# A hybrid SSD and gMLP layer on eight cores: decay exponents from rows of cumulated sums instead of TensorE products, in a new order of steps

**Profiler page.** How to read it: one execution, slowest core, us unless ns; L and a number is a source line. 1 busy time by engine, 2 the same in 40 slices (tenths; PEclk the granted TensorE clock), 3 DMA queues, 4 the chain that set the end, 5 groups by cost and what they waited for, 6 DMA issues and landing times.

```text
span 1460.2 us, 32455 instructions; the slowest of 8 cores (1400.3 to 1460.2 us)
## 1 busy us (share of the span) xinstructions
PE 1305.0 (89%) x11138; PEld 939.1 (64%) x11138; DVE 956.0 (65%) x1946; ACT 831.7 (57%) x1443; POOL 675.3 (46%) x499
## 2 busy tenths in 40 slices
...
DMA packets 71497, 136.41 MB, mean 93 GB/s; under 512 B 9213, under 2 KB 44039, under 8 KB 71327
## 3 DMA queue, kind: packets, MB, share of 16 engines
...
## 4 chain that ended last, share of the span: by engine, by line
PE 74%; issue 6%; ACT 6%; DVE 5%; POOL 4%; DMA 3%; SPq 1%; ACTq 0%; DVEq 0%; POOLq 0%
PE psX L1078 19%; PE psG L1036 16%; PE psO L1279 14%; PE psO L1102 7%; POOL xs L879 2%; DMA wx<-w_in 2%; PE psG L1244 2%; PE psQ L1254 2%; PE psG L1049 2%; DVE acc L1624 2%; PE psG L1152 2%; ACT xs L1333 1%; PE psQ L1263 1%; ACT hT L1360 1%; PE psO L1004 1%
## 5 line engine op out<-in xcount | busy, mean ns | idle before, releaser
L1624 DVE SCALAR_TENSOR_TENSOR acc<-psX,smallc,acc 128x256 f32<-128x256 f32 (+1 forms) x1056 | 436.8, 473 | 153.4 <-ACT acc L1387 151.1
L1078 PE MATMUL psX<-hT,wx 128*128 128x259 bf16 (+1 forms) x2816 | 349.2, 278 | 11.5 <-DVE acc L1624 9.5
L1078 PEld LDWEIGHTS psX<-hT,wx 128*128 128x128 bf16 x2816 | 270.7, 99 | 69.6 <-issue 15.1
L1387 ACT ACTIVATE acc<-psX,smallc 128x256 f32<-128x256 f32 (+1 forms) x352 | 193.6, 562 | 156.5 <-PE psX L1078 155.5
L971 POOL TENSOR_TENSOR EW<-EW,mCBT 128x1024 bf16<-128x1024 bf16 x58 | 122.7, 2126 | 108.3 <-ACT EW L1523 108.2
L864 POOL TENSOR_TENSOR small<-small,smallc 128x2 f32<-128x2 f32 (+1 forms) x33 | 23.0, 697 | 286.8 <-DVE small L1564 286.8
L1036 PE MATMUL psG<-hM,wg 128*128 128x256 bf16 (+1 forms) x960 | 115.9, 276 | 11.5 <-ACT hT L1360 4.9
L1409 ACT ACTIVATE bufA<-acc 128x512 bf16<-128x512 f32 (+1 forms) x132 | 80.4, 623 | 78.3 <-DVE acc L1624 77.4
L1036 PE MATMUL psG<-hM,wu 128*128 128x256 bf16 (+1 forms) x960 | 111.1, 269 | 12.7 <-ACT hT L1360 8.4
L879 POOL TENSOR_TENSOR xs<-xin,small 128x1024 bf16<-128x1024 f32 x63 | 118.0, 1893 | 2.9
L1036 PE MATMUL psG<-hT,wz 128*128 128x256 bf16 (+1 forms) x960 | 111.6, 274 | 2.7 <-ACT EW L1523 2.7
...
## 6 DMA issues: line engine op xcount, KB each, us to landing
...
```

What stands on the lines that cost most here:

```text
L1078: r = e.matmul(dst, lhsT=wx[:, kc, (2 * t + c) * 128:(2 * t + c + 1) * 128], rhs=hT[g % 2][:, kc, 4:132] if g == nf + nm else hT[g % 2][:, ...
L1387: e.activation(out=dst, in_=src, func=AF.Identity, scale=cw[:, i, 3:4], bias=cb[:, i:i + 1]).then_inc(acc_full, 1)
L1624: op = e.scalar_tensor_tensor(out=dst, in0=src, scalar=cw[:, i, k:k + 1], in1=dst, op0=ALU.mult, op1=ALU.add)
```

**Old kernel.**

| what | before |
|---|---|
| timed, median (lowest to highest) | 1519.37 us (1457.9 to 1622.52) |
| profiled execution, slowest core (core 5, a tail core) | span 1460.2 us |
| profiled execution, all cores | 1400.3 to 1460.2 us |
| PE busy | 1305.0 us (89%) |
| DVE busy | 956.0 us (65%) |
| ACT busy | 831.7 us (57%) |
| POOL busy | 675.3 us (46%) |
| chain that ended last | PE 74%, issue 6%, ACT 6%, DVE 5%, POOL 4%, DMA 3% |

**Computes.**

```python
dt = jax.nn.softplus(dt_raw + dt_bias)
a = -jnp.exp(a_log)
a_cum = jnp.cumsum(dts * a, axis=2)                       # within a chunk, per head
seg = a_cum[:, :, :, None] - a_cum[:, :, None, :]
decay = jnp.exp(jnp.where(mask, seg, -inf))               # lower triangle
cb = jnp.einsum('bclgn,bcsgn->bclsg', cs, bs)
w_ls = cb[..., None] * decay * dts[:, :, None]
y_diag = jnp.einsum('bclsgr,bcsgrp->bclgrp', w_ls, xs)
...
y = y_diag + y_off + d_skip * xs;  ssd_out = y * silu(z)
gmlp_out = silu(gt) * u * (w_s LN(v) + b_s)
out = x + gate * rms_norm(concat([ssd_out, gmlp_out]) @ w_out)
```

**Change tried.** Before, the exponents of a chunk came from TensorE: GpSimd made M2 = dA times the mask (two multiplications per chunk), and four products of a 128x128 mask with a 128x512 slice of M2 gave the sums between two positions for 16 heads. Now `cu` in part 1 also computes the cumulated sums with the heads on partitions; ScalarE copies them to AR, and a DMA stores them to memory (`acr_scr`). In part 2 a DMA (`rl`) reads the 16 rows of a chunk into all 128 partitions (R, two buffers of 1 MB), and `sb` on GpSimd subtracts the own position's sum (AC) from each head's row and takes the minimum with 0, in sixteen instructions of 128x128. ScalarE then takes the exponential from R in SBUF, two instructions per chunk. The upper triangle is still zeroed by the masked C B product. M2 and its steps are gone; the decode states SH now lie in the memory of the weights wx and are loaded after the last projection that reads these. All orders of steps are new, with a list of its own for head and tail cores.

```diff
-BESIDE = """
-ev.F.0.0 me.-1.0 g.0.0 ge.0.0 sl.-1.4 mx.-1.1 ev.F.0.1 hc.0 tf.-1.0 xb.0.0 me.-1.1 tf.-1.1 xd.-1.0 tb.-1 xa.0.0 tp.0.0
-sl.0.0 v.0.0 xb.0.1 bt.-1 ms.-1 hd.-1 dt.0 xd.-1.1 vs.0.0 xa.0.1 sq.F.1 tp.0.1 dq.0 sl.0.1 u.0.0 xb.0.2 vn.0.0 ue.0.0
...
+ORDERS = {"head": {}, "tail": {}}
+
+ORDERS["tail"]["START"] = """
+xb.0.0 rv.F.1 xa.0.0 xa.0.1 tp.0.0 xb.0.1 sq.F.1 sl.0.0 xs.F.1 dt.0 dq.0 tp.0.1 dp.0 xb.0.2 cu.0 ce.0 tr.F.1.0 xa.0.2
+ev.F.1.0 tp.0.2 xb.0.3 sl.0.1 ws.0.0 ev.F.1.1 sl.0.2 tr.F.1.1 xa.0.3 tp.0.3 ws.0.1 xb.0.4 xa.0.4 sl.0.3 tf.0.0 tp.0.4
...
+ORDERS["tail"]["BESIDE"] = """
+ev.F.0.0 me.-1.0 ev.F.0.1 sl.-1.4 g.0.0 ge.0.0 mx.-1.1 tf.-1.0 me.-1.1 xb.0.0 tf.-1.1 xa.0.0 xd.-1.0 tb.-1 sl.0.0
+v.0.0 xb.0.1 ms.-1 hd.-1 xd.-1.1 bt.-1 tp.0.0 dt.0 xa.0.1 sq.F.1 vs.0.0 u.0.0 tp.0.1 dq.0 sl.0.1 ue.0.0 xb.0.2 hc.0
...
-        part1(0)
-        part1(1)
-        for step in (("sq", "M", 0), ("rv", "M", 0), ("xs", "M", 0), ("tr", "M", 0, 0), ("ev", "M", 0, 0),
-                     ("tr", "M", 0, 1), ("ev", "M", 0, 1)):
-            add(True, *step)
+        for token in orders["START"]:
+            kind, rest = entry(token)
+            add(True, kind, *rest)
         for q in range((nf - 2) // 4):
             beside(2 + 4 * q, 3 * q)
         add(True, "sl", nf - 1, 4)
         add(True, "me", nm - 3, 0)
         add(True, "hl", 0)
         with_dt[nf] = nm - 2
-        part1(nf)
+        for token in orders["MID"]:
+            kind, rest = entry(token)
+            if kind in ("sq", "rv", "xs", "tr", "ev"):
+                add(True, kind, "M", nm - 2 + rest[1], *rest[2:])
+            elif kind in ("g", "ge", "u", "ue", "v", "vs", "vn", "mx", "me"):
...
-    add(True, "m2", 0, 0)
+    add(True, "rl", 0, 0)
+    add(True, "rl", 0, 1)
+    add(True, "sb", 0, 0, 0)
+    add(True, "sb", 0, 0, 1)
...
+    acr_d = nc.dram_tensor("acr_scr", [NMAX + 1, 32, 128], F32).ap()
...
-        DA = sb("DA", [128, NCH * 16], F32)
+        AC = sb("AC", [128, NCH * 16], F32)
...
+        AR = dtw[0:32, 1:3, :].rearrange("p a c -> p (a c)")
...
-        M2 = sb("M2", [128, 16, 128], BF16)
+        R = [sb("R%d" % i, [128, 16, 128], F32) for i in range(2)]
...
-        SH = [sb("SH%d" % i, [128, D], F32) for i in range(4)]
+        SH = [wx[:].rearrange("p k m -> p (k m)").bitcast(F32)[:, i * D:(i + 1) * D] for i in range(4)]
...
+                        e.wait_ge(d_ar, 16 * (nm + 1))
+                    elif step == ("xb", nf + nm, 5):
+                        e.wait_ge(x_full, 2 * N["xb"][step])
                         for sq in range(4):
-                            e.dma_start(out=SH[sq][:], in_=sssm_d[sq]).then_inc(d_sh, 16)
+                            e.dma_start(out=SH[sq], in_=sssm_d[sq]).then_inc(d_sh, 16)
+                    elif kind == "rl":
+                        _, s, j = step
+                        ch = chunk(s, j)
+                        if ch >= 2:
+                            e.wait_ge(exp_full, 2 * (ch - 1))
+                        e.dma_start(out=R[ch % 2][:], in_=acr_d[s, 16 * j:16 * j + 16, :][None, :, :].to_broadcast([128, 16, 128])
+                                    ).then_inc(d_R[ch % 2], 16)
+                    elif kind == "ce" and 0 <= dt_of(step[1]) <= nm:
+                        m = dt_of(step[1])
+                        w = 16 if m == nm else 32
+                        e.wait_ge(ar_full, m + 1)
+                        e.dma_start(out=acr_d[m, 0:w, :], in_=AR[0:w, :]).then_inc(d_ar, 16)
                     elif kind == "hl":
                         s = step[1]
...
-                            e.wait_ge(da_ready, N["dp"][step])
-                            e.tensor_copy(out=DA[:, 32 * m:32 * m + w], in_=dtw[:, 4, 32:32 + w]).then_inc(dt_kept, 1)
...
-                    elif kind == "m2":
-                        _, s, j = step
+                    elif kind == "sb":
+                        _, s, j, hh = step
                         ch = chunk(s, j)
-                        v = 1 if s == nm else 0
-                        if N["m2"][step] > 1:
-
-                            ps_, pj = prev_chunk(s, j)
-                            slot, c_ = g_use[("sg", ps_, pj, 1, 1)]
-                            e.wait_ge(g_full[slot], c_)
-                            slot, c_ = g_use[("sg", ps_, pj, 1, 0)]
-                            e.wait_ge(g_full[slot], c_)
-                        e.wait_ge(dt_kept, 2 * (nm + 1))
-                        for hh in range(2):
-                            e.tensor_tensor(out=M2[:, hh * 8:(hh + 1) * 8, :],
-                                            in0=DA[:, 16 * ch + 8 * hh:16 * ch + 8 * hh + 8][:, :, None].to_broadcast([128, 8, 128]),
-                                            in1=cmB[:, 1 + 2 * v, :][:, None, :].to_broadcast([128, 8, 128]), op=ALU.mult
-                                            ).then_inc(m2_full, 1)
+                        if ch == 0:
+                            e.wait_ge(dtd_full, N["ce"].total)
+                        e.wait_ge(d_R[ch % 2], 16 * (ch // 2 + 1))
+                        for h in range(8 * hh, 8 * hh + 8):
+                            r = e.tensor_scalar(out=R[ch % 2][:, h, :], in0=R[ch % 2][:, h, :],
+                                                scalar1=AC[:, 16 * ch + h:16 * ch + h + 1], scalar2=0.0,
+                                                op0=ALU.subtract, op1=ALU.min)
+                        r.then_inc(seg_full, 1)
                     elif kind == "em":
                         _, s, j, hh = step
-                        for part_ in range(2):
-                            slot, c_ = g_use[("sg", s, j, hh, part_)]
-                            e.wait_ge(g_free[slot], c_)
+                        e.wait_ge(exp_full, 2 * chunk(s, j) + hh + 1)
                         slot, c_ = g_use[("cb", s, j)]
                         e.wait_ge(g_free[slot], c_)
                         e.tensor_tensor(out=EW[:, hh * 8:(hh + 1) * 8, :], in0=EW[:, hh * 8:(hh + 1) * 8, :],
...
+                        if 0 <= m <= nm:
+                            w = hi - 32
+                            e.matmul(o_[0:w, 192:320], lhsT=dA[:, 32:hi], rhs=cmF[:, 1 + 2 * v, :], start=True, stop=True)
...
-                    elif kind == "sg":
-                        _, s, j, hh = step
-                        v = 1 if s == nm else 0
-                        e.wait_ge(m2_full, 2 * N["m2"][("m2", s, j)] - 1 + hh)
-                        for part_ in range(2):
-                            slot = g_take(step + (part_,))
-                            e.matmul(psG[slot][:, :], lhsT=cmB[:, 2 + 2 * v, :], rhs=M2[:, 8 * hh + 4 * part_:8 * hh + 4 * part_ + 4, :],
-                                     start=True, stop=True).then_inc(g_full[slot], 1)
...
+                        if 0 <= m <= nm:
+                            w = 16 if m == nm else 32
+                            if m > 0:
+                                e.wait_ge(d_ar, 16 * m)
+                            e.copy(out=AR[0:w, :], in_=psG[slot][0:w, 192:320]).then_inc(ar_full, 1)
+                            e.copy(out=AC[:, 32 * m:32 * m + w], in_=psG[slot][:, 32:32 + w])
...
-                        for part_ in range(2):
-                            slot, c_ = g_use[("sg", s, j, hh, part_)]
-                            e.wait_ge(g_full[slot], c_)
-                            e.activation(out=EW[:, 8 * hh + 4 * part_:8 * hh + 4 * part_ + 4, :],
-                                         in_=psG[slot][:, :].rearrange("p (h l) -> p h l", h=4), func=AF.Exp).then_inc(g_free[slot], 1)
+                        ch = chunk(s, j)
+                        e.wait_ge(seg_full, 2 * ch + hh + 1)
+                        e.activation(out=EW[:, 8 * hh:8 * hh + 8, :], in_=R[ch % 2][:, 8 * hh:8 * hh + 8, :], func=AF.Exp
+                                     ).then_inc(exp_full, 1)
...
+                        stored = sum(1 for k_, m_ in with_dt.items() if k_ < k and 0 <= m_ <= nm)
+                        if stored:
+                            e.wait_ge(d_ar, 16 * stored)
```

More of the change, by code:

```diff
@@ L36 @@
[L36 to L45, removed]
@@ L55 @@
-tp.0.2 ge.0.3 ue.0.3 me.0.0 cu.0 ce.0 xb.0.3 xa.0.3 tp.0.3 sl.0.2 wl gt.0 sl.0.3
-""".split()
[L59 to L63, removed]
@@ new lines @@
+ev.F.1.0 tp.0.2 xb.0.3 sl.0.1 ws.0.0 ev.F.1.1 sl.0.2 tr.F.1.1 xa.0.3 tp.0.3 ws.0.1 xb.0.4 xa.0.4 sl.0.3 tf.0.0 tp.0.4
+sl.0.4 ws.0.2 xb.1.0 xd.0.0 xa.1.0 hd.0 xd.0.1 hc.1 tp.1.0 bt.0 tb.0 tf.0.1 sq.F.2 rv.F.2 sl.1.0 ms.0 xb.1.1 dt.1
+xa.1.1 hu.0 xs.F.2 dq.1 tp.1.1 dp.1 xb.1.2 ws.0.3 cu.1 xa.1.2 ce.1 ev.F.2.0 tr.F.2.0 tp.1.2 sl.1.1 ws.1.0 tr.F.2.1
+ev.F.2.1 sl.1.2 tp.1.3 xa.1.3 xb.1.3 ws.1.1 xb.1.4 xa.1.4 sq.M.0 sl.1.3 ws.1.2 tp.1.4 sl.1.4 rv.M.0 tr.M.0.0 ev.M.0.0
+xs.M.0 ws.1.3 ev.M.0.1 tr.M.0.1
@@ new lines @@
+""".split()
+ORDERS["tail"]["BESIDE"] = """
+ev.F.0.0 me.-1.0 ev.F.0.1 sl.-1.4 g.0.0 ge.0.0 mx.-1.1 tf.-1.0 me.-1.1 xb.0.0 tf.-1.1 xa.0.0 xd.-1.0 tb.-1 sl.0.0
```

(74 more changed lines are left out.)

52 lines of the change are left out of this document (19 added, 33 removed).

**Effect.** Change in run time: +9.6%.

The changed kernel takes 1599.89 us (median of 4 runs, 1594.31 to 1621.77). Its ratio to the kernel before is 1.0963, with a 95% interval of 1.0938 to 1.0989: slower by 9.6%. The ratio leaves out disturbed executions, which the median of before (1488.63 us for its 4 runs) holds; the lowest run of before is 1457.13 us. The slowest core is again a tail core, core 1, with 1598.8 us (1453.6 us before); a head core went from 1404.3 to 1553.6 us (core 4).

A forecast was written before the change was run, and what follows sets the result against it. TensorE was taken to bound the slowest core's second part. From 1460 us, 25 off for products, 4 added in part 1, 12 off for order and 2 added at the end gave 1429, with fewer bank waits 1425 us, range 1395 to 1485.

The forecast's parts named there:

- TensorE bounds the loop, and taking the exponent products off it returns 25 us: Part 2, slowest core: removing four 128x512 products gives back 0.86 us a chunk, 25 us over 29 chunks.
- The further 4 us for fewer waits on PSUM banks: Evictions no longer behind wanted PSUM banks: fewer bank waits take the sum from 1429 to 1425 us.
- Sixteen small subtractions cost 4.0 to 5.6 us, so GpSimd keeps room: GpSimd, part 2: 250 to 350 ns each, in place of 3.8 us a chunk; GpSimd near 10.5 of 12.5 us.
- GpSimd works 8.7 of 13.3 us a chunk: Part 2 before the change: GpSimd's busy time per chunk, from 130.87 and 200 us over 15 chunks.
- The way to the slower side, GpSimd sets the pace: Part 2: 550 ns a subtraction, GpSimd 13.7 us a chunk, kernel about 1475 us; slower by over 2%: chance 0.08.
- Memory traffic: Part 2: the row of sums is loaded two chunks ahead; the forecast's sum has no term for it.
- The new order gives 12 us: New order of steps, where TensorE waits (43 us of 100 to 400, 23 us of 400 to 700): 12 us saved.
- The small float product and two evictions, 4 us in part 1: Part 1: each step gains one small float product and two evictions, adding about 4 us over 15 steps.
- The later load of the decode states may return 2 us at the end: End of the kernel: loading behind the last projection may return 2 us, yet the sum counts it as +2.

The follow-up runs named there:

- the single pass: The changed kernel with its sixteen small subtractions a chunk replaced by two wide ones, minimum left out, exponent scaled by 1/1024: 1454.7 us, ratio to before 0.9976.

**Why the prediction was wrong.**

The forecast was 1425 us and the kernel took 1599.89. The main cause of the 9.6% is GpSimd's time for the sixteen small subtractions of a chunk: 16 x 704 ns = 11.3 us, where two multiplications took 3.8 us. GpSimd's in-order queue, with the hand-overs in it, became the loop, at 24.8 us a chunk instead of 20.9: on a tail core, from 900 to 1300 us, GpSimd's lines are 58.9% of the chain that ended last, where three lines of TensorE had 77.0% before. With the sixteen replaced by two wide subtractions of 1903 ns (the minimum left out and the exponent scaled down), and all else of the change kept, the kernel took 1454.7 us. In between, 7.6 us of subtractions a chunk gave a loop of 21.9 us when they were the wide ones done twice, and of 21.6 us when they were of the changed kernel's own kind, cut to other widths (1510.4 and 1496.89 us, one run each).

**TensorE bounds the loop, and taking the exponent products off it returns 25 us: right as long as GpSimd keeps room, which in the changed kernel it did not.** With the wide subtractions the loop from the first to the last masked exponential (the step that multiplies the exponentials of a chunk by C B) on a tail core ran 570.8 us, against 595.0 before: 24.2 us. TensorE was busy for 395.88 of 400 us. The further 4 us for fewer waits on PSUM banks were not there to be had: before, TensorE was idle for 0.39 us of the 400.

**Sixteen small subtractions cost 4.0 to 5.6 us, so GpSimd keeps room: wrong, and this is the step that failed.** The 250 to 350 ns were read from a copy of 24 bf16 elements (220 ns). The instruction took 704 ns on average (median 702). The medians at 64 and 128 columns (489 and 702 ns) give 276 ns plus 3.33 ns a column, and this line meets a third one, 3689 ns at 1024 columns, within 5 ns. With 704 ns in its place, the forecast's own account gives 13.6 - 3.8 + 11.3 = 21.1 us of work, and with the 4.2 us of waits (below) 25.3 us a chunk, near the 24.8 measured. A tiny instruction says what an instruction costs to start and nothing of what it costs per column, and a multiplication of two spread operands (1902 ns for 1024 columns, 1.86 ns each with its start) is no bound for a subtraction with a scalar and a minimum behind it.

**GpSimd works 8.7 of 13.3 us a chunk: wrong in the count.** The 15 chunks belonged to a window of 300 us, the busy time to one of 200. A chunk was 20.9 us with 13.6 of GpSimd. The share was the same, so this alone would not have turned the forecast: with 4.0 to 5.6 us for the subtractions GpSimd would have worked 14 to 15.5 us of 20.

**The way to the slower side, GpSimd sets the pace: it named the engine rightly, was too small in size and rested in part on the wrong count.** It took 550 ns a subtraction and a time of 1475 us, and compared GpSimd's work alone with TensorE's: 13.7 us against 12.5. With the right count that is 13.6 - 3.8 + 8.8 = 18.6 us against 20.0, and by work alone GpSimd would not have set the pace. What the comparison left out are the waits in the queue, 4.2 us in each chunk, which did not go away when it was the bottleneck: GpSimd's power and its final addition each wait for VectorE, and the store waits for the addition (33.6, 24.5 and 9.2 us in 400 us). In the changed kernel 20.6 us of work and 4.2 us of waits make the 24.8. A kernel with the wide subtraction done twice shows that the waits count: GpSimd worked 17.2 us a chunk, less than the 20.0 that the single pass needed in all, and the chunk took 21.9 and the kernel 1510.4 us.

**Memory traffic: given no price, rightly for the loop.** Each chunk loads 1 MB more, but the kernel with the wide subtractions moves 133 GB/s in the loop, the slow one 106, and is 145 us shorter.

**The new order gives 12 us: wrong in sign.** The kernel before with the new order and its old exponents took 1473.46 us, 0.9% more than before (0.6 to 1.2%). On the tail cores the last store of part 1 came between 5.3 us earlier and 14.3 us later (5.4 us later on the mean), the first masked exponential another 8.4 us later, and the loop was unchanged. Why part 2 starts that much later after the last store was not tested. TensorE's waits in the two stretches of 300 us on which the 12 us were founded hardly changed: on one tail core it was busy for 255.53 and 277.23 us before, and for 260.33 and 274.48 us in the changed kernel. That there are waits does not say that another order removes them.

**The small float product and two evictions, 4 us in part 1: about that on the tail cores, within their spread, and clearly more on the head cores.** The kernel with the new order alone lacks them, and the store of the sums to memory. Its last store of part 1 stands at 826.5 us on the mean of the four tail cores (821.7 to 834.3), against 831.2 us (825.3 to 834.2) with them and the wide subtractions: 4.6 us, no more than the cores differ among each other. On the head cores it is clear, 601.8 us (601.1 to 602.5) against 613.0 (612.2 to 614.1): 11 us over 19 steps. What of it is the product, the evictions or the store was not separated. The head cores end some 50 us before the tail cores, so this costs the kernel nothing.

**The later load of the decode states may return 2 us at the end: wrong in sign.** From the last masked exponential to the end a tail core took 26.7 us before and 29.0 us in the changed kernel, on the mean of four; the end was also reordered, and the two were not told apart. The later start of part 2, the longer part 1 and these 2.4 us are why the kernel with wide subtractions gains only 0.2% and not the 24 us of its loop.

The place of the subtractions in the queue did not matter. With the decay of the state ahead of them the kernel took 1606.34 us; VectorE's wait for the decay went, and TensorE waited for the exponentials instead.
